# Reading each picked row of the second expert table once in a PEER layer

## The edit

The gathers now run through all of u, then all of v. When a block's picks are known, VectorE also writes them as float32 (and times -2), TensorE repeats them over all partitions, and ScalarE copies them into one line of 4,096 picks. Each tile n is then compared with itself (a mask keeps later partitions) and with all later tiles, in two halves of 2,048 columns: by ScalarE for tiles 0 to 10 and the even ones after that, as a square and a relu, and by VectorE for the other odd ones. The 0/1 results serve twice. Their sums say whether a pick comes again later: its index is then pushed out of bounds and the gather skips that row. And TensorE multiplies them with the tiles' own weights, so that the weights of equal picks add up on the last of them. The comparisons use five buffers in turn, and one is free again when TensorE has added it. The plan of steps interleaves all this with the dots and the rows of v.

```diff
+peer keys line peer*3 spread peer keys line peer*2 keys spread*2 line*2
+same*2 dot*4 flag dot*3 flag dot gelu dot weigh same dot*3 flag same dot*3 flag same dot take dot gelu
+dot flag turned put weigh same dot*2 flag same dot*3 flag same dot gelu dot*2 flag weigh same dot*2 take
+turned dot flag same put dot*2 flag same vrow*4 dot flag vrow*2 same flag same vrow gelu same flag*2
+take turned weigh vrow same put same flag*2 vrow*2 same take turned same flag*2 put vrow same*2
+flag*2 vrow same take turned same flag*2 put vrow same*2 flag*2 vrow same take turned same flag*2
+put vrow same*2 flag*2 vrow same take turned same flag*2 put same*2 flag*2 take turned put vrow*16
+norm
...
-GATHERS = [(w, b, i) for w, b in (("u", 0), ("u", 1), ("v", 0), ("u", 2), ("v", 1), ("u", 3), ("v", 2), ("v", 3))
-           for i in range(PER)]
+GATHERS = [(w, b, i) for w in ("u", "v") for b in range(PAIRS) for i in range(PER)]
...
+PIECES = [(n, h) for n in range(TILES) for h in range(n // HALF_T, 2)]
+SAME = 5
+SWEPT_BY_VECTOR = {n for n in range(11, TILES, 2)}
+def sweep(n, h):
+    return max(P * (n + 1) - P * HALF_T * h, 0), P * HALF_T
...
 # ScalarE, "same": tile n against the later tiles
+                    for y in mine:
+                        q = PIECE[y]
+                        if q >= SAME:
+                            act.wait_ge(s_merged, q - SAME + 1)
+                        c0, c1 = sweep(*y)
+                        h0 = P * HALF_T * y[1]
+                        act.activation(same[q % SAME][:, c0:c1], picks[:, h0 + c0:h0 + c1], ACT.Square,
+                                       bias=pick_m[:, n // PER, n % PER:n % PER + 1], scale=2.0).then_inc(s_gap, 1)
+                    for y in mine:
...
+                        act.activation(same[q % SAME][:, c0:c1], same[q % SAME][:, c0:c1], ACT.Relu, bias=1.0, scale=-1.0,
+                                       accum_out=count[:, 1 + y[1], n:n + 1]).then_inc(s_sweep["A"], 1)
...
 # GpSimd, the gathers
+                if w == "v":
+                    pool.wait_ge(s_keep, PER * b + i + 1)
+                elif i == 0:
                     pool.wait_ge(s_idx, b + 1)
...
+                    n = PER * b + i
+                    at_ = bass.IndirectOffsetOnAxis(ap=rest_of[:, n:n + 1], axis=0)
+                    pool.indirect_dma_start(out=slot(g)[:], out_offset=None, in_=a["experts_v"], in_offset=at_,
+                                            bounds_check=NEXPERT - 1, oob_is_err=False).then_inc(s_gath[g % SLOTS], 16)
...
 # VectorE, "same" and "flag"
+                    dve.scalar_tensor_tensor(same[q % SAME][:, c0:c0 + P], picks[:, P * n:P * (n + 1)], mine, later[:],
+                                             ALU.is_equal, ALU.mult, accum_out=count[:, 0, n:n + 1]).then_inc(s_diag, 1)
+                    for y in [y for y in SWEEPS if y[0] == n and n in SWEPT_BY_VECTOR]:
...
+                        dve.tensor_scalar(same[q % SAME][:, c0:c1], picks[:, h0 + c0:h0 + c1], mine, None, ALU.is_equal,
+                                          ALU.add, accum_out=count[:, 1 + y[1], n:n + 1]).then_inc(s_sweep["D"], 1)
...
+                    step(dve.scalar_tensor_tensor(total[:, w], count[:, 1, w], count[:, 2, w], count[:, 0, w], ALU.add,
+                                                  ALU.add))
+                    dve.tensor_scalar(keep[:, w], total[:, w], 1.5, None, ALU.is_le)
+                    step(dve.tensor_scalar(drop[:, w], total[:, w], 1.5, 2.0 * NEXPERT, ALU.is_gt, ALU.mult))
+                    dve.tensor_tensor(rest_of[:, w], pick[:, n // PER, n % PER:n % PER + 1], drop[:, w],
+                                      ALU.add).then_inc(s_keep, 1)
...
 # TensorE, "same": the weights of equal picks are added
+                    for h in range(n // HALF_T, 2):
+                        if (n, h) in SWEPT:
+                            pe.wait_ge(*swept(n, h))
+                        c0 = max(P * n - P * HALF_T * h, 0)
+                        for j in range(c0 // 512, 4):
+                            c = max(c0 - 512 * j, 0)
+                            last = pe.matmul(bub[h][32 * j:32 * (j + 1), c:512], own_w[:, n, :],
+                                             same[PIECE[n, h] % SAME][:, 512 * j + c:512 * (j + 1)],
+                                             start=n == 0, stop=n == 4 * (4 * h + j) + 3)
+                        last.then_inc(s_merged, 1)
...
 # TensorE, "vrow": one gathered tile of v
+                    if n % 4 == 0:
+                        pe.wait_ge(s_sum_w, n // 4 + 1)
+                    g = GATHER["v", n // PER, n % PER]
+                    if n >= TILES - PER:
+                        for _ in range(3):
+                            pe.matmul(kvb[0][:, 0:2 * P], ident, scaled[:, 0:2 * P], start=True, stop=True)
+                    pe.wait_ge(*gathered(g))
+                    for c in range(4):
+                        last = pe.matmul(acc[0][TO * c:TO * (c + 1), :], sum_w[:, n, :],
+                                         slot(g)[:, 512 * c:512 * (c + 1)], start=False, stop=n == TILES - 1)
+                    last.then_inc(s_vused, 1)
```

More of the change, by code:

```diff
@@ L92 @@
 probs_T*2 out_lat*2 proj_s out_lat*2 value*4 fold proj_a*2 proj_s proj_a*2 own proj_a gains proj_a*11
-gains mix_T out*16 norm h_T h_rep peer*4 gains*2 peer*2 keys peer*3 spread peer keys peer*3 spread
-peer keys peer*2 keys dots spread dots spread values dots values dots values*2 norm
+gains mix_T out*16 norm h_T h_rep peer*4 gains*2 peer*2 keys peer*3 spread
+peer keys line peer*3 spread peer keys line peer*2 keys spread*2 line*2
[6 more added lines that the diff above has]
+norm
 """
@@ L160 @@
 NTH = {x: 1 + sum(EMPTIER[y] == EMPTIER[x] for y in SMALL[:n]) for n, x in enumerate(SMALL)}
-GATHERS = [(w, b, i) for w, b in (("u", 0), ("u", 1), ("v", 0), ("u", 2), ("v", 1), ("u", 3), ("v", 2), ("v", 3))
-           for i in range(PER)]
+GATHERS = [(w, b, i) for w in ("u", "v") for b in range(PAIRS) for i in range(PER)]
 GATHER = {x: n for n, x in enumerate(GATHERS)}
 SLOTS = MORE + RING
+TILES = PAIRS * PER
+HALF_T = TILES // 2
+PIECES = [(n, h) for n in range(TILES) for h in range(n // HALF_T, 2)]
+PIECE = {x: q for q, x in enumerate(PIECES)}
+SAME = 5
+NEXPERT = NKEY * NKEY
+SWEPT_BY_VECTOR = {n for n in range(11, TILES, 2)}
+def sweep(n, h):
+    return max(P * (n + 1) - P * HALF_T * h, 0), P * HALF_T
+SWEEPS = [x for x in PIECES if sweep(*x)[0] < sweep(*x)[1]]
+SWEPT = {x: 1 + sum((y[0] in SWEPT_BY_VECTOR) == (x[0] in SWEPT_BY_VECTOR) for y in SWEEPS[:q])
+         for q, x in enumerate(SWEEPS)}
 LAST_CARRY = next(n for n, s in enumerate(STEPS) if s == ("carry", SC - 1))
@@ L238, in build @@
         z_own = at("z_own", 160, [P, STILES, 2, TO])
-        junk = at("junk", 160, [P, D])
+        same = [at(f"same{i}", kib, [P, P * HALF_T]) for i, kib in enumerate((80, 88, 160, 144, 198.5))]
+        picks = at("picks", 176, [P, TILES * P])
         ssm_m = [at(f"ssm_m{i}", 168 + 2 * i, [P, 512]) for i in range(2)]
@@ L322, in build @@
         wgt = at("wgt", 213.5, [P, PAIRS, PER], F32, 384)
-        wd = [at(f"wd{i}", 214.5 + i, [P, PER, TO]) for i in range(2)]
+        pick = at("pick", 213.5, [P, PAIRS, PER], F32, 512)
+        pick_m = at("pick_m", 213.5, [P, PAIRS, PER], F32, 640)
+        own_w = at("own_w", 206.5, [P, TILES, TO])
+        sum_w = at("sum_w", 168, [P, TILES, TO])
+        sum_rows = [at("sum_rows0", 192, [P, 512]), at("sum_rows1", 214.5, [P, 512])]
+        later = at("later", 217, [P, P])
+        count = at("count", 217, [P, 3, TILES], F32, 512)
+        total = at("total", 217, [P, TILES], F32, 896)
+        drop = at("drop", 217, [P, TILES], F32, 1024)
+        keep = at("keep", 217, [P, TILES], F32, 1152)
+        rest_of = at("rest_of", 217, [P, TILES], U32, 1280)
         s_land = [sem(f"unit_landed{i}") for i in range(SLOTS)]
@@ L354, in build @@
         s_gath = [sem(f"rows_gathered{i}") for i in range(SLOTS)]
-        s_dot, s_gel, s_wd, s_vused = sem("dots_made"), sem("expert_gelu"), sem("weights_spread"), sem("values_used")
+        s_dot, s_gel, s_own_w, s_vused = sem("dots_made"), sem("expert_gelu"), sem("own_weights"), sem("values_used")
+        s_pick, s_line, s_lined = sem("picks_made"), sem("picks_repeated"), sem("picks_copied")
+        s_later, s_diag, s_gap = sem("later_mask_made"), sem("own_tile_compared"), sem("gaps_squared")
+        s_sweep = {"A": sem("swept_by_scalar"), "D": sem("swept_by_vector")}
+        s_merged, s_keep, s_take = sem("piece_added"), sem("picks_flagged"), sem("sums_taken")
+        s_turn_w, s_sum_w = sem("sums_turned"), sem("sum_weights_ready")
         s_rows, s_scaled, s_outd = sem("rows_ready"), sem("residual_scaled"), sem("out_written")
@@ L393, in landed, with swept @@
             return s_land[HOME[u]], 16 * NTH_AT[u]
+        def swept(n, h):
+            return s_sweep["D" if n in SWEPT_BY_VECTOR else "A"], SWEPT[n, h]
         def slot(g):
@@ L601, in _ @@
```

(138 more changed lines are left out.)

## The program it belongs to

```python
def peer_ffn(h, w_pq, sub_keys, u_tab, v_tab):          # h: 256 tokens x 2048, 8 heads, K = 16
    q = (h @ w_pq).reshape(Bsz, S, PEER_HEADS, 2, PEER_KEY_HALF)
    s = einsum('bshcd,hcnd->bshcn', q, sub_keys)
    v1, i1 = top_k(s[..., 0, :], K); v2, i2 = top_k(s[..., 1, :], K)
    top, pos = top_k(v1[..., :, None] + v2[..., None, :], K)       # over K * K candidates
    expert = take(i1, pos // K) * N_KEYS + take(i2, pos % K)       # 8 heads x 16 per token
    gate = softmax(top)
    act = gelu(einsum('td,tkd->tk', x, u_tab[expert]))
    return einsum('tk,tkd->td', gate * act, v_tab[expert])
h = layer_norm(alpha * h + hybrid_mixer(h)); h = layer_norm(alpha * h + peer_ffn(h))
```

## Where the time went without the edit

| what | before |
|---|---|
| time, median of 3 runs | 611.53 us (610.24 to 611.64) |
| the profiled execution's own time | 614.17 us |
| its span (slowest core, core 0) | 612.3 us |
| spans of the eight cores | 603.7 to 612.3 us |
| busy: TensorE, VectorE, GpSimd, ScalarE | 68%, 36%, 34%, 13% |
| read from HBM, mean | 200.10 MB, 327 GB/s |
| of it by the software queue (the gathers) | 67.11 MB, 32.2% of the DMA engines' time |

### One profiled run, no edit

How to read it: one execution, slowest core, us unless ns; L and a number is a source line. 1 busy time by engine, 2 the same in 40 slices (tenths; PEclk the granted TensorE clock), 3 DMA queues, 4 the chain that set the end, 5 groups by cost and what they waited for, 6 DMA issues and landing times.

```text
span 612.3 us, 5738 instructions; the slowest of 8 cores (603.7 to 612.3 us)
## 1 busy us (share of the span) xinstructions
PE 418.8 (68%) x2200; PEld 170.7 (28%) x2200; DVE 217.8 (36%) x560; ACT 80.2 (13%) x152; POOL 209.4 (34%) x247
## 2 busy tenths in 40 slices
PE   0899989999989978978695659753106305503694
PEld 0534334345644423536220013322000000000142
DVE  6930100016589301110000020777997371173002
ACT  3601112000220134221010003011000000000000
POOL 2299898600016320000000000212565484385310
PEclk9988877888868997979785556655555555555588
DMA  8999999889999999999999999999999999999993
GB/s 262 321 348 325 312 349 346 296 255 335 340 342 346 346 310 339 345 347 348 339 330 342 348 341 346 340 333 325 344 338 342 343 340 330 336 345 348 337 322 131
DMA packets 28172, 200.72 MB, mean 328 GB/s; under 512 B 3401, under 2 KB 3529, under 8 KB 3826
## 3 DMA queue, kind: packets, MB, share of 16 engines
q1 hardware_dynamic: 18432, 131.89, 63.7%
q0 software_dynamic: 9216, 67.11, 32.2%
q10 hardware_dynamic: 498, 1.37, 0.8%
HBM read 200.10 MB, written 0.26 MB: 327 GB/s over the span
## 4 chain that ended last, share of the span: by engine, by line
PE 45%; DMA 24%; POOL 10%; DVE 9%; issue 9%; ACT 2%; DVEq 0%; POOLq 0%; ACTq 0%
PE bank L1149 11%; PE bank L1161 11%; DMA extra<-in_stream 8%; DMA ring<-in_stream 8%; POOL ring L699 6%; DMA ring<-in_experts_v,idx 5%; PE bank L1171 5%; DVE junk L1075 5%; POOL extra L699 4%; PE bank L1251 3%; PE bank L1336 2%; PE bank L1143 1%; PE bank L1320 1%; DMA prm<-in_ssm_prm 1%; DMA gains<-in_ln_mix 1%
## 5 line engine op out<-in xcount | busy, mean ns | idle before, releaser
L699 POOL DMA_INDIRECT extra<-in_experts_u,idx x18 | 27.7, 1538 | 192.7 <-DVEq L1064 166.4
L1161 PE MATMUL bank<-ring,hT 128*128 128x512 f32 x128 | 69.7, 709 | 2.6 <-DMA ring<-in_stream 2.6
L1426 PE MATMUL bank<-ring,wd 128*32 128x512 f32 x160 | 37.0, 1015 | 44.9 <-DMA ring<-in_experts_v,idx 44.9
L1149 PE MATMUL bank<-ring,hT 128*32 128x512 f32 x376 | 61.5, 765 | 4.5 <-DMA ring<-in_stream 4.2
L1426 PE MATMUL bank<-extra,wd 128*32 128x512 f32 x96 | 18.5, 854 | 59.9 <-DMA extra<-in_experts_v,idx 59.9
L1075 DVE SCALAR_TENSOR_TENSOR junk<-ring,h_rep 128x2048 f32<-128x2048 f32 x14 | 32.1, 2292 | 41.6 <-DMA ring<-in_experts_u,idx 40.5
L1075 DVE SCALAR_TENSOR_TENSOR junk<-extra,h_rep 128x2048 f32<-128x2048 f32 x18 | 41.2, 2292 | 7.8 <-DMA extra<-in_experts_u,idx 7.1
L699 POOL DMA_INDIRECT ring<-in_experts_v,idx x20 | 36.3, 1816 | 21.7 <-issue 15.7
L1161 PEld LDWEIGHTS bank<-ring,hT 128*128 128x128 f32 x128 | 28.1, 225 | 41.7 <-issue 40.8
L820 DVE TENSOR_TENSOR ssm_m<-bank,bb_rows 128x512 f32<-128x512 f32 x16 | 10.3, 684 | 71.9 <-PE bank L1251 71.8
L680 POOL TENSOR_TENSOR xs<-z_own,turns 128x512 f32<-128x512 f32 x4 | 5.1, 1275 | 72.3 <-DVE z_own L877 72.3
(11 more groups left out here) (313 smaller groups left out, 636.8 us busy)
## 6 DMA issues: line engine op xcount, KB each, us to landing
ring<-in_stream SPq DMA_DIRECT2D x93, 1024.0 KB, 17.5
extra<-in_stream SPq DMA_DIRECT2D x29, 1024.0 KB, 20.4
x<-in_x SPq DMA_DIRECT2D x2, 1024.0 KB, 8.1
bc_in<-in_ssm_bc SPq DMA_DIRECT2D x1, 1024.0 KB, 15.4
keysT<-in_keysT ACTq DMA_DIRECT2D x1, 1024.0 KB, 11.5
ring<-in_kr SPq DMA_DIRECT2D x1, 512.0 KB
ring<-in_experts_v,idx POOLq DMA_INDIRECT x20, 14.9
extra<-in_experts_u,idx POOLq DMA_INDIRECT x18, 15.0
```

The lines of the kernel that those rows point to most:

```text
L699: pool.indirect_dma_start(out=slot(g)[:], out_offset=None, in_=a["experts_" + w], in_offset=at_).then_inc(s_gath[g % SLOTS], 16)
L1149: last = pe.matmul(o, source[stage](k), w[:, 512 * j:512 * (j + 1)], start=p == 0, stop=p == parts - 1)
L1161: last = pe.matmul(o[t][:], hT[:, 4 * p + j, t * P:(t + 1) * P], w[:, 512 * j:512 * (j + 1)], start=p == 0 and j == 0, stop=p == 3 and j == 3)
L1426: last = pe.matmul(acc[0][TO * c:TO * (c + 1), :], wd[b % 2][:, i, :], slot(g)[:, 512 * c:512 * (c + 1)], start=False, stop=n == PAIRS * P ...
```

## A guess before measuring

The prediction took flags to pace v after about 507 us and TensorE to set the end: last summed weights at 572 us, 29 us of rows to 601, plus 6.5 for norm and store, gave 607 us, between 595 and 624.

## Measured

The kernel needs nearly the same time, 0.42% less.

The changed kernel takes 609.02 us (median of 15 runs, 606.66 to 621.31), beside 611.46 us before on the same chip (610.24 to 613.14): a ratio of 0.9958, 95% interval 0.9944 to 0.9972. That is about 2.6 us or 0.42% faster: clear of noise, though the interval reaches down to 0.28%, just under the bound of 0.3%. The highest run is left out of the ratio, since one die's clock fell in it.

The account below looks back on a forecast made before the run.

Parts of the forecast that it names:

- What was to be won: Gathers of v: 12 to 25% of picks repeat, so skipping rows saves 12 to 24 us of transfers at most.
- ScalarE's two passes: Comparisons on ScalarE: two passes over 49,408 elements a partition, about 115 us by 1234 ns for 1,024.
- starts and table loads: ScalarE's overhead in the comparisons: raises its work from about 115 us to 130 us.
- last flags: End of the comparisons: the last decisions on which v rows to skip come at about 565 us.
- last summed weights: End of adding the weights of equal picks: at about 572 us, ahead of sixteen v rows on TensorE.
- The flags setting the pace of v: Gathers of v after about 507 us: they wait for flags and some of the saving is lost, no size given.
- TensorE's tail: Sixteen v rows behind the last sums, filling matmuls for the last eight: about 29 us, ending at about 601 us.
- The feared slow clock: About 38 sums and rows after the last dot at half clock, 1.94 us each: 625 us; slower had chance 0.31.
- the norm and the store: Kernel's end after the last v row: adds 6.5 us to about 601 us.
- 64 gathers at 3.05 us: Last third of the kernel before: full DMA queues, 1 MiB a gather, about 197 us in all.
- 32 dots at 2.29 us: VectorE from about 430 us: dots hold it 76 us, stretched by some ten flags to about 527 us.

## Review

### Why the prediction was right, and where it missed

The forecast was 607 us, between 595 and 624, and faster. Measured were 609.02 us against 611.46: the direction and the range held, but the gain of 2.6 us is little more than half of the 4.5 forecast, and that the forecast came so near owes something to luck, as told below.

**The main cause.** The change takes 4.02 MB out of the gathers, 11.7 us at their own rate, and the kernel gets 2.6 us, mainly because the queues then starve: the flags that say which rows of v to read come later than the queues could use them. Between 520 and 560 us the queues are 85.6% busy on average over the eight cores, which is 5.8 us idle, while they are 99% busy with every flag computed but all rows read. With the list of rows made early from other data, and all comparisons still running, the kernel took 606.13 us, 3.9 us less by the ratios to the kernel before (0.9895 against 0.9958). With all flags computed but no row skipped it took 614.77 us, 2.4 us more than before.

**What was to be won.** The forecast took 12 to 25% of repeated picks; 12.0% were found, the value it gave for even picking. The assumed likeness of tokens added next to nothing.

**The comparisons.** The forecast put ScalarE's two passes at 115 us, from 1.234 us for 1,024 elements; they took 97.6 us, 1.99 us for a square of 2,048 and 1.90 us for a relu. That is the term that was mis-sized, since a row of 1,024 elements was scaled up in proportion: in the changed kernel a square of 1,024 took 1.13 us, of 2,048 less than twice that. The Trainium skill, in ScalarE: Activation LUTs, section What ACT_TABLE_LOAD costs, gives 280 ns and 0.833 ns per element for a bias read from a tensor, which is 1.99 us at 2,048; the trace agrees with 1.991 us. For starts and table loads the forecast added 15 us without a row; the trace shows 7.6 us, 34 reads of the sums in 6.3 us and one table load of 1.28 us. The forecast ended near the right place all the same (last flags at 565 us, last summed weights at 572; traced 566.5 and 568.6), because waits that it left out took the difference: ScalarE started at 438.7 us and not at about 430, when the picks had been repeated over the partitions, and waited 15.5 us for TensorE to free the comparison buffers and 5.3 us for dots ahead of the gelus.

**The flags setting the pace of v.** Right as a mechanism, but never priced by itself: the forecast let TensorE's work after the last sums set the end and gave the idle queues no number. Both hold within a few us. In the changed kernel rows still wait 2.8 us for transfers in the last 30 us. With the early list the transfers end 7 us ahead of the last row and TensorE has no wait left. Without the filling matmuls, and the flags as they are, nothing was won (ratio 0.9967, interval 0.9942 to 0.9992); with the early list and no filling matmuls the kernel took 605.42 us, not separable from the early list alone. Leaving out the fill also let the clock fall to 0.50, so these two runs don't show what less work on TensorE would give at full clock.

**TensorE's tail.** Forecast as 29 us for the sixteen rows behind the last sums, with their fill; traced 30.0 us, from 568.6 to 598.6 us, of which 2.8 us are waits for transfers.

**What was left out.** The added work costs 2.4 us before anything is skipped, and the forecast had no term for it. The order of the gathers is not the reason: the kernel before with u ahead of v, and four buffers of weights instead of two as this order needs, took 612.71 us beside 612.72. In the trace with nothing skipped the DMA moves 334 GB/s from 430 to 560 us where the order alone moves 338.5 (averages of eight cores, one execution each), about 1.6 us of it. Moving three dots ahead of the first comparisons left the queue's hole in place and gave no gain over the changed kernel that can be told from none (0.9940, interval 0.9922 to 0.9959, against 0.9958); the rest is open.

**The feared slow clock.** The case for a slower kernel, sums and rows at half clock after the last dot, did not come: on the slowest core TensorE was 73 to 97% busy from 520 us on and its granted clock stood at full speed, 1.00 (2.4 GHz), so a row took about 1.06 us and not 1.94. Without the filling matmuls it was 0.50 (1.2 GHz) in the last rows, and they took 1.94 us.

**Luck in the sum.** By the row of 1.234 us for 1,024 elements, two passes over 49,408 elements are 119 us and not 115; with these 4 us the forecast would have been 611 us, no gain at all. The sum also ends with the trace's span: it put the last row's end at 601 us and added 6.5 for the norm and the store, where the trace has 598.6 us and a span of 605.2. That the median run took 609.02 us, 3.8 us more than this span, stands in no term of the sum. Two other figures of the forecast don't follow from their rows, without changing the sum: 64 gathers at 3.05 us are 195 us and not 197, and 32 dots at 2.29 us are 73 us and not 76.

**The account.** Of 11.7 us, 2.4 go to the added work and 3.9 to late flags, 2.6 are measured. Of the 2.8 that remain, 0.5 are the 0.16 MB more that the early list reads; the rest fits TensorE's backlog in the traces, but no timed run brought it back, so that part is argued and not shown.

### What to carry to other kernels

When a decision saves transfers, price when the decision is made as well as how many bytes it saves: a transfer that waits for it can lose on an empty queue what the bytes give, and a queue that stays full with the bytes left in shows how much. An engine that follows the transfers closely can become the next limit within a few us, so look at what would end last once the queues are ahead. And time the preparation without its benefit once: it tells the cost of the work from the worth of the skip.

### What the runs showed of the hardware

A row whose index is out of bounds still makes a packet: 9,216 packets in the software queue with and without skipping, 478 of them shrunk below 512 bytes. The bytes go (63.20 MB for 67.11), the packets stay.

In the changed kernel's trace GpSimd's gather instruction took 0.94 us beside an idle VectorE and 1.9 to 3.0 us, once 5.2 us, beside dots back to back, which read two tensors. Beside comparisons with one tensor input it took 0.99 us, as one at 541.74 us within a comparison from 541.46 to 543.54 us (GpSimd's line, then VectorE's; below them the same pair beside a dot, and a gather at 432.27 us, when VectorE was idle):

```profile
541.74 0.99 POOL L788 DMA_INDIRECT extra<-in_experts_v,rest_of  x1 [0.27 <-issue]
...
541.46 2.08 DVE L1195 TENSOR_SCALAR_CACHE_REDUCE same<-picks,pick 128x1792 f32<-128x1792 f32 x1
...
442.06 2.51 POOL L782 DMA_INDIRECT extra<-in_experts_u,idx  x1 [8.85 <-DVE extra L1164]
...
441.48 2.28 DVE L1164 SCALAR_TENSOR_TENSOR extra<-extra,h_rep 128x2048 f32<-128x2048 f32 x1
...
432.27 0.94 POOL L782 DMA_INDIRECT ring<-in_experts_u,idx  x1 [1.82 <-issue]
```

By the Trainium skill, GPSIMD Engine Reference, section Specifications, GpSimd shares its SBUF interfaces with VectorE and contends with instructions in a 2-port mode or with two SBUF inputs; these rows agree, and the comparisons with one tensor input did not slow the gathers.
